# Moving dot products between the retrieval, plain and output stages of a hybrid decoder block

## The chip, the cores and the metric

The kernel runs on one core of one Trainium2 chip. The metric is the device time of one execution in microseconds (us), as the median of several runs. The engines are called here by their own names: TensorE (PE, with its weight loads PEld), VectorE (DVE), ScalarE (ACT), GpSimd (POOL) and SyncE (SP, which only issues DMAs).

## The reference, cut to what matters

The block takes 512 tokens of width 1024. After two norms and two token mixers comes a retrieval of experts, and that part is what the change touches:

```python
q = (xf @ w_query).reshape(t, PEER_HEADS, 2, HALF_QUERY)
scores = jnp.einsum('thpk,hpnk->thpn', q, sub_keys)
v1, i1 = lax.top_k(scores[:, :, 0], 16); v2, i2 = lax.top_k(scores[:, :, 1], 16)
best, pos = lax.top_k(all pairs v1 + v2, 16)          # per head
experts = e1 * 128 + e2                               # 8 heads x 16 = 128 per token
gates = softmax(best)
a = gelu(einsum('cd,ced->ce', xc, expert_u[experts])) * gates
out = einsum('ce,ced->cd', a, expert_v[experts])
```

There are 16384 experts, each with a row of u and a row of v of 1024 float32. At the end come the residual sum and a last norm.

## The kernel before, in words

**Two ways to do the experts.** For most tokens (384 less 16 of the last, the "dense" ones) the kernel doesn't gather. It multiplies all tokens with all of u: 128 tiles of 128 experts, in 32 steps of four tiles (line 1022, `u_tile`), keeps gelu of the result, and in the output stage multiplies it by a matrix of gates and by all of v, again 128 tiles (line 1092, `v_tile`). Every float32 product is done as three products of split numbers: a weight tile w_raw is loaded by SP, ACT rounds it to w_hi (line 581), VectorE subtracts to get w_lo (line 1142), and TensorE then needs both. There are four weight slots; ACT may overwrite slot b only when TensorE has done the tile four before.

The first 128 tokens go the other way. Each of their 128 experts is a gather of one row of u per token (POOL, line 530, 128 rows of 4 KB), and a **dot** on VectorE of that row with the token (`dot`, line 1507, a multiply with a sum, and a short read of the accumulator). Later comes a gather of the row of v and a multiply-add into out_tok (`v_row`, line 1694). 16 more dots (`dot_extra`, line 1514) serve the last 16 tokens, with other indices. So there are 144 dots (U_ROWS), then 128 rows of v. Both go through the same four row buffers in a fixed order; the gather of row q waits until the dot of row q - 4 is done.

**Where the dots stand.** VectorE's program is written out by hand, and the dots are filled in between its other work by counts. For each u tile VectorE also does the w_lo of the tile four further on (`u_split`, line 1391). The stages are:
- retrieval (lines 1546 to 1558): steps 1 to 11, four tiles each, while VectorE searches the best keys and decodes the indices; at every even step DOTS_TOPK dots follow the search.
- before the masks (lines 1570 to 1584, 1634 to 1646): twelve tiles, with DOTS_BEFORE dots. Between the last of them stand the first masks (`mask_keys`, `mask_gates`): matrices of 0 and 1 from which TensorE (line 1070) builds the matrix of gates in the rounds that follow. Mask n is for 16 tokens.
- six rounds (`dve_round`, line 1618) of two steps, with masks, nine dots a round.
- the plain steps 27 to 30 (line 1652): w_lo and DOTS_PLAIN dots per tile.
- the output stage (lines 1684 to 1718): for each v tile a_f (the gated activations, line 1675), w_lo, and a_lo (line 1681), with a_hi by ACT (line 839) between them. Behind the first four tiles stood one dot per tile until none was left. Then VectorE waits for ACT's gelu of all dots (line 859), which ACT does after group gelu_dots_at of four tiles, and from tile first_row on come the 128 rows of v, spread evenly up to tile 126. act_in (stored activations) and g_in (the matrix of gates) are loaded by SP between the weights. The last three tiles start together (line 1125).

The counts also place the extra 16 dots (EXTRA_FIRST), and with them the store and loads of their indices on POOL's queue (lines 539 to 549) and a wait on ACT (line 819).

Of the kernel before, what the change touches and what calls it, by code (L numbers as in the profile page):

```python
# [56 lines left out]
SLOTS = 4  # L57
# [23 lines left out]
U_ROWS = PAIRS + EXTRA  # L81
# [10 lines left out]
TOPK_STEPS = CHUNKS * PAIRS_OF_HEADS - 4  # L92
# [9 lines left out]
MASKS_PER_ROUND = TOKENS_PER_ROUND // MASKED  # L102
GATE_PARTS = 3

DOTS_TOPK = 2
DOTS_BEFORE = (1, 1, 1, 1, 1, 1, 1, 2, 1, 1, 1, 1)
DOTS_ROUND = (1, 1, 1, 1, 1, 1, 1, 2)
DOTS_PLAIN = (2, 2, 2, 2)
ROWS_V = (DOTS_TOPK * (TOPK_STEPS // 2 - 1) + sum(DOTS_BEFORE) + ROUNDS * sum(DOTS_ROUND)
          + (U_STEPS - 1 - PLAIN_AT) * sum(DOTS_PLAIN))  # L110
EXTRA_FIRST = DOTS_TOPK * (TOPK_STEPS // 2 - 1) + sum(DOTS_BEFORE)
EXTRA_END = EXTRA_FIRST + EXTRA
EXTRA_SHOWN = EXTRA_FIRST - sum(DOTS_BEFORE) + ROW_SLOTS
assert EXTRA_END <= EXTRA_FIRST + 2 * sum(DOTS_ROUND) and EXTRA == MASKED
KEPT_STEPS = 5
assert U_STEPS - KEPT_STEPS >= PLAIN_AT and KEPT_STEPS == 5
PIECE = 32
N_PIECES = DT // PIECE
BLOCK = 4
# [38 lines left out]
def u_row(q):  # L158

    if EXTRA_FIRST <= q < EXTRA_END:  # L160
        return True, q - EXTRA_FIRST
    return False, q if q < EXTRA_FIRST else q - EXTRA
# [51 lines left out]
def build(nc, x_t, params_d, w_in_d, pool_d, gate_d, w_out_d, query_d, keys_d, u_d, v_d, u_rows, gain_d, out_d,  # L214
          act_dram, g_dram, index_dram, extra_dram):
    ctx = ExitStack()
    with ctx:
# [98 lines left out]
                 for k, region in enumerate((g_build, MemoryMap(nc, masks_at)))]  # L316
        g_sb = g_build("g_sb", [P, 2, KEYS, PIECE])
        assert g_build.at <= peer.at
# [4 lines left out]
        xn_part = MemoryMap(nc, xn_at)  # L323
        g_in = [region(f"g_in{k}", [P, N_PIECES, E2_BLOCK, PIECE])
                for k, region in enumerate((v_part, xn_part))]
# [239 lines left out]
        def _(act):  # L565
# [281 lines left out]
                    split_weight(SLOTS * g + (AT_V + b), b, g + (AT_V // SLOTS + 1))  # L847
                    split_a(SLOTS * g + b, b)

            gelu_dots_at = (SLOTS + U_ROWS - ROWS_V) // SLOTS  # L850
            for g in range(1, gelu_dots_at + 1):
                v_group(g)

# [281 lines left out]
        def _(dve):  # L1135
# [3 lines left out]
            def split_weight(n, slot):  # L1139

                dve.wait_ge(hi_done, n + 1)
                dve.tensor_tensor(w_lo[:, slot, :], w_raw[:, slot, :], w_hi[:, slot, :].bitcast(F32),  # L1142
                                  ALU.subtract).then_inc(lo_done, 1)
# [247 lines left out]
            def u_split(step, b):  # L1391
                dve.wait_ge(act_ready, SLOTS * step + (b + 1))
                dve.sem_inc(bank_free[b], 1)
                split_weight(SLOTS * step + (AT_U + SLOTS + b), b)
# [122 lines left out]
            def u_dots(first, count):  # L1517

                for q in range(first, first + count):
                    kind, r = u_row(q)  # L1520
                    if q == EXTRA_FIRST:
                        dve.wait_ge(x_extra_ready, 2 * EXTRA_GROUPS)
                    (dot_extra if kind else dot)(r, q % ROW_SLOTS, q // ROW_SLOTS + 1)
# [21 lines left out]
            rows_done = 0  # L1545
            for n in range(1, TOPK_STEPS):
# [3 lines left out]
                if n % 2 == 0:  # L1550
                    search(chunk, i, at, [a, b, c, d])
                    if n == 2:
                        dve.wait_ge(x_tok_ready, 2)
                    u_dots(rows_done, DOTS_TOPK)
                    rows_done += DOTS_TOPK
                else:
# [13 lines left out]
            def before_masks(n):  # L1570

                first = rows_done + sum(DOTS_BEFORE[:n])
                u_split(TOPK_STEPS + n // SLOTS, n % SLOTS)
                u_dots(first, DOTS_BEFORE[n])
# [11 lines left out]
            def mask_keys(n, tokens, buffer):  # L1586

                shape = [P, MASKED // 2, KEYS, 2]
                keys = iota_key[:].unsqueeze(1).broadcast_to(shape)
                at = lambda tensor: tensor[:, tokens].rearrange("p (s x) -> p s x", x=2).unsqueeze(2).broadcast_to(shape)  # L1590
                dve.tensor_tensor(masks[buffer][:, GATE_PARTS], keys, at(e2_b), ALU.is_equal).then_inc(keys_masked, 1)
                dve.tensor_tensor(masks[buffer][:, 0], keys, at(e1_b), ALU.is_equal)

            def mask_gates(n, tokens, buffer):

                shape = [P, MASKED // 2, KEYS, 2]
                dve.wait_ge(keys_masked, n + 1)
                for k in range(GATE_PARTS):
                    gates = gate_b[:, k, tokens].rearrange("p (s x) -> p s x", x=2).unsqueeze(2).broadcast_to(shape)
                    last = dve.tensor_tensor(masks[buffer][:, 1 + k], masks[buffer][:, GATE_PARTS], gates, ALU.mult)  # L1600
                last.then_inc(masks_ready, 1)
# [39 lines left out]
            chain.did(dve.tensor_tensor(gate_b[:, 2, :], gate_rest[:], gate_b[:, 1, :], ALU.subtract))  # L1641
            chain.wait()
            mask_keys(0, slice(0, MASKED), 0)
            before_masks(2 * SLOTS + 2)
            mask_gates(0, slice(0, MASKED), 0)
            before_masks(2 * SLOTS + 3)

            rows_done += sum(DOTS_BEFORE)
            for s in range(ROUNDS):
# [2 lines left out]
            for step in range(PLAIN_AT, U_STEPS - 1):  # L1652
                for b in range(SLOTS):
                    u_split(step, b)
                    u_dots(rows_done, DOTS_PLAIN[b])
                    rows_done += DOTS_PLAIN[b]
            assert rows_done == ROWS_V


            def mask_a(g, b):  # L1660
# [12 lines left out]
                if m >= 2:  # L1673
                    dve.wait_ge(al_ready, m - 1)
                dve.tensor_tensor(a_f[:, b % 2, :].rearrange("p (c t) -> p c t", t=PIECE),  # L1675
                                  source.rearrange("p (c t) -> p c t", t=PIECE),
                                  g_in[g // BLOCK % 2][:, :, g % BLOCK * SLOTS + b, :], ALU.mult).then_inc(af_ready, 1)
# [11 lines left out]
            def v_row(r, slot, times):  # L1689

                dve.wait_ge(rows_loaded[slot], 16 * times)
                if r > 0:
                    dve.wait_ge(v_rows_used, r)
                dve.scalar_tensor_tensor(out_tok[:], rows[:, slot, :], dots[:, ds(r)], out_tok[:], ALU.mult, ALU.add  # L1694
                                         ).then_inc(v_rows_used, 1)

            def v_split(g, b):
                mask_a(g, b)
                split_weight(SLOTS * g + (AT_V + b), b)
                mask_lo(SLOTS * g + b, b)  # L1700


            dots_left = U_ROWS - ROWS_V
            first_row = SLOTS + dots_left + 2
            v_done = 0
            for m in range(SLOTS, KEYS):
                v_split(m // SLOTS, m % SLOTS)
                if m < SLOTS + dots_left:
                    u_dots(ROWS_V + m - SLOTS, 1)
                if m == first_row - 1:  # L1710

                    dve.wait_ge(tok_opened, 2)
                    dve.wait_ge(dots_gelu, 1)
                    chain.did(dve.tensor_tensor(dots[:], dots[:], flat(best), ALU.mult))
                    chain.wait()
                while m >= first_row and v_done < min(PAIRS, -(-PAIRS * (m - first_row + 1) // (KEYS - 1 - first_row))):
                    v_row(v_done, v_done % ROW_SLOTS, (U_ROWS + v_done) // ROW_SLOTS + 1)
                    v_done += 1
# [76 lines left out]
```

## Time and profile before

| | us |
|---|---|
| median of 3 runs (1655.5 to 1657.14) | 1656.54 |
| the profiled execution's own time | 1656.94 |
| its span, first to last instruction | 1655.1 |
| TensorE busy (matmuls) | 1635.4, 99% |
| VectorE busy | 1308.1, 79% |
| ScalarE busy | 686.3, 41% |
| GpSimd busy | 363.6, 22% |

All times in views are from the start of the span. Matmuls are pipelined: one starts while the one before still counts as busy, so short gaps of TensorE are seen better from the starts of its instructions than from the busy share. In a row of the timeline come the start, the time taken, the engine, the line, the operation, and in brackets the idle time of the engine ahead of it with what ended it. In a group of instructions, after the bar, come the time it was busy, the mean of one in ns, and the idle time of the engine just ahead of such instructions with what ended most of it. The granted clock of TensorE is at its full level (shown as 1.00, that is 2.4 GHz) in all the stretches that matter here.

### The profile page before, as it was taken

Reading aid. Unit: us, or ns where it says so; the run is one execution under the profiler, and the core shown is the slowest. Engines: PE = TensorE matmul, PEld = TensorE weight load, DVE = VectorE, ACT = ScalarE, POOL = GpSimd, SP = SyncE. Lnnn points to the kernel's source line nnn. Section 1 sums busy time; section 2 is a strip of 40 time slices with the busy share of each in tenths; the row PEclk is TensorE's granted clock in tenths of the full one; section 3 lists DMA queues with packets and bytes.
Section 4 is the critical chain, followed back from the end, with each engine's and each line's share of the span. In section 5 each row is a group of like instructions: output and inputs, shape, how many; then the busy total and the mean of one; then the engine's idle time right before and its main releaser. Section 6 shows DMA issues by size and latency. Waiting matters only on the chain.

```text
span 1655.1 us, 26018 instructions
## 1 busy us (share of the span) xinstructions
PE 1635.4 (99%) x8981; PEld 1447.8 (87%) x8981; DVE 1308.1 (79%) x2336; ACT 686.3 (41%) x921; POOL 363.6 (22%) x286
## 2 busy tenths in 40 slices
PE   9999999999999999999999999999999999999998
PEld 7888888888889999999999999988888888888886
DVE  6955633335549999998999998677887999999997
ACT  5322433334335333344666666433334333333334
POOL 0000000000000110013222222551221556554451
PEclk9999999999999999999999999999999999999999
DMA  4432322322322666569999999998999999999995
GB/s 166 128 101 92 123 98 92 101 92 99 108 83 87 217 222 208 191 216 342 323 339 336 331 336 338 389 369 292 324 366 346 359 415 410 415 412 393 416 381 199
DMA packets 126919, 424.34 MB, mean 256 GB/s; under 512 B 16384, under 2 KB 19472, under 8 KB 125200
## 3 DMA queue, kind: packets, MB, share of 16 engines
q1 hardware_dynamic: 75168, 232.85, 39.4%
q0 software_dynamic: 39264, 142.64, 23.2%
q10 hardware_dynamic: 12432, 48.26, 7.5%
q8 instruction: 17, 0.28, 0.1%
q14 instruction: 38, 0.31, 0.1%
HBM read 375.18 MB, written 48.51 MB: 256 GB/s over the span
## 4 chain that ended last, share of the span: by engine, by line
PE 62%; DVE 19%; DMA 11%; issue 7%; POOL 1%; ACT 0%; SPq 0%; DVEq 0%; POOLq 0%; ACTq 0%
PE bank L913 15%; PE bank L915 14%; PE bank L914 14%; DMA act_in<-act_dram 5%; PE bank L1088 4%; PE bank L1090 4%; PE bank L1089 4%; DVE w_lo L1142 4%; PE bank L1070 4%; DMA rows<-u_rows,expert 4%; DVE out_tok L1694 3%; DMA rows<-v,expert 2%; DVE a_f L1675 2%; DVE a_lo L1681 2%; DVE rows L1507 1%
## 5 line engine op out<-in xcount | busy, mean ns | idle before, releaser
L1142 DVE TENSOR_TENSOR w_lo<-w_raw,w_hi 128x1024 fp32r<-128x1024 f32 x347 | 423.9, 1222 | 153.3 <-ACT w_hi L581 152.1
L913 PE MATMUL bank<-xn_hi,w_hi 128*128 128x368 f32 (+1 forms) x1472 | 517.3, 351 | 7.6 <-DVE w_lo L1142 7.6
L914 PE MATMUL bank<-xn_lo,w_hi 128*128 128x368 f32 (+1 forms) x1472 | 510.9, 347 | 0.0
L915 PE MATMUL bank<-xn_hi,w_lo 128*128 128x368 f32 (+1 forms) x1472 | 510.8, 347 | 0.0
L581 ACT ACTIVATE w_hi<-w_raw 128x1024 fp32r<-128x1024 f32 x347 | 365.7, 1055 | 293.5 <-PE bank L1090 153.2
L530 POOL DMA_INDIRECT rows<-u_rows,expert x128 | 147.5, 1153 | 1013.0 <-DVE expert L1543 545.4
L1088 PE MATMUL bank<-w_hi,a_hi 128*128 128x512 f32 x768 | 299.0, 389 | 2.0 <-DVE a_lo L1681 2.0
L913 PEld LDWEIGHTS bank<-xn_hi,w_hi 128*128 128x128 f32 x1472 | 276.2, 188 | 27.3 <-issue 6.9
L1090 PE MATMUL bank<-w_hi,a_lo 128*128 128x512 f32 x768 | 298.8, 389 | 0.0
L1089 PE MATMUL bank<-w_lo,a_hi 128*128 128x512 f32 x768 | 298.8, 389 | 0.0
L914 PEld LDWEIGHTS bank<-xn_lo,w_hi 128*128 128x128 f32 x1472 | 276.4, 188 | 17.4 <-issue 0.2
L915 PEld LDWEIGHTS bank<-xn_hi,w_lo 128*128 128x128 f32 x1472 | 276.2, 188 | 17.6
L530 POOL DMA_INDIRECT rows<-v,expert x128 | 192.7, 1505 | 176.1 <-DVE out_tok L1694 147.0
L1507 DVE SCALAR_TENSOR_TENSOR rows<-rows,x_tok 128x1024 f32<-128x1024 f32 x128 | 155.3, 1221 | 22.4 <-DMA rows<-u_rows,expert 22.4
L1088 PEld LDWEIGHTS bank<-w_hi,a_hi 128*128 128x128 f32 x768 | 144.1, 188 | 32.7 <-DVE w_lo L1142 1.9
L1694 DVE SCALAR_TENSOR_TENSOR out_tok<-rows,dots,out_tok 128x1024 f32<-128x1024 f32 x128 | 164.1, 1282 | 9.8 <-DMA rows<-v,expert 6.9
L1090 PEld LDWEIGHTS bank<-w_hi,a_lo 128*128 128x128 f32 x768 | 144.1, 188 | 29.9
L1089 PEld LDWEIGHTS bank<-w_lo,a_hi 128*128 128x128 f32 x768 | 144.2, 188 | 29.7
L738 ACT ACTIVATE act_out<-bank 128x368 f32<-128x368 f32 x112 | 53.6, 478 | 245.3 <-PE bank L915 242.9
L839 ACT ACTIVATE a_hi<-a_f 128x384 fp32r<-128x384 f32 x128 | 66.7, 521 | 179.7 <-DVE a_f L1675 179.6
L752 ACT ACTIVATE g_sb<-bank 128x512 f32<-128x512 f32 x96 | 101.3, 1171 | 2.9 <-issue 2.5
L1600 DVE TENSOR_TENSOR masks<-masks,gate_b 128x2048 bf16<-128x2048 bf16 x72 | 83.9, 1222 | 0.0
(222 smaller groups left out, 1445.9 us busy)
## 6 DMA issues: line engine op xcount, KB each, us to landing
w_raw<-u SPq DMA_DIRECT2D x128, 512.0 KB, 4.6
w_raw<-v SPq DMA_DIRECT2D x128, 512.0 KB, 6.8
g_dram<-g_sb ACTq DMA_DIRECT2D x12, 2048.0 KB, 9.7
g_in<-g_dram SPq DMA_DIRECT2D x84, 256.0 KB, 8.9
act_dram<-act_out ACTq DMA_DIRECT2D x54, 384.0 KB, 5.3
act_in<-act_dram SPq DMA_DIRECT2D x54, 384.0 KB, 7.7
w_raw<-gate SPq DMA_DIRECT2D x32, 512.0 KB, 3.2
w_raw<-w_in SPq DMA_DIRECT2D x31, 512.0 KB, 3.3
```

The lines of the kernel that those rows point to most:

```text
L530: pool.indirect_dma_start(out=rows[:, slot, :], out_offset=None, in_=table.rearrange("a p d -> (a p) d"), in_offset=bass.IndirectOffsetOnA ...
L581: act.activation(w_hi[:, slot, :], w_raw[:, slot, :], ACT.Copy).then_inc(hi_done, 1)
L752: act.activation(g_sb[:, k, :, t:t + TOKENS_PER_GROUP].rearrange("p e t -> p t e"), bank[4 + q % SLOTS][:].rearrange("p (t e) -> p t e", e ...
L913: pe.matmul(out, hi, x_hi, start=k == 0, stop=False)
L914: pe.matmul(out, hi, x_lo, start=False, stop=False)
L915: last = pe.matmul(out, lo, x_hi, start=False, stop=k == NB - 1)
L1088: pe.matmul(out, a_h, v_hi, start=first, stop=False)
L1089: pe.matmul(out, a_h, v_lo, start=False, stop=False)
L1090: return pe.matmul(out, a_l, v_hi, start=False, stop=final)
L1142: dve.tensor_tensor(w_lo[:, slot, :], w_raw[:, slot, :], w_hi[:, slot, :].bitcast(F32), ALU.subtract).then_inc(lo_done, 1)
L1507: dve.scalar_tensor_tensor(rows[:, slot, :], rows[:, slot, :], 1.0, x_tok[:], ALU.mult, ALU.mult, accum_out=dots[:, ds(r)]).then_inc(rows_ ...
L1694: dve.scalar_tensor_tensor(out_tok[:], rows[:, slot, :], dots[:, ds(r)], out_tok[:], ALU.mult, ALU.add).then_inc(v_rows_used, 1)
```

## The change

One dot instead of two at each even step of the retrieval, seven instead of eight in a plain step, and the two dots that stood between and behind the first masks now both stand behind them. The nine dots that are left over go to the output stage: there are 44 there instead of 35, in 30 tiles instead of 35, alternately one and two (DOT_TILES, `dots_at`). The gelu of the dots on ACT comes after group 8 instead of 9, and the first row of v at tile 37 instead of 41.

```diff
-DOTS_TOPK = 2
+DOTS_TOPK = 1
 DOTS_BEFORE = (1, 1, 1, 1, 1, 1, 1, 2, 1, 1, 1, 1)
 DOTS_ROUND = (1, 1, 1, 1, 1, 1, 1, 2)
-DOTS_PLAIN = (2, 2, 2, 2)
+DOTS_PLAIN = (2, 2, 1, 2)
...
+DOTS_LEFT = U_ROWS - ROWS_V
+DOT_TILES = -(-2 * DOTS_LEFT // 3)
+GELU_GROUP = (SLOTS + DOT_TILES - 1) // SLOTS
...
-            gelu_dots_at = (SLOTS + U_ROWS - ROWS_V) // SLOTS
+            gelu_dots_at = GELU_GROUP
...
             mask_keys(0, slice(0, MASKED), 0)
-            before_masks(2 * SLOTS + 2)
+            u_split(TOPK_STEPS + 2, 2)
             mask_gates(0, slice(0, MASKED), 0)
-            before_masks(2 * SLOTS + 3)
+            u_split(TOPK_STEPS + 2, 3)
+            u_dots(rows_done + sum(DOTS_BEFORE[:2 * SLOTS + 2]), sum(DOTS_BEFORE[2 * SLOTS + 2:]))
...
-            dots_left = U_ROWS - ROWS_V
-            first_row = SLOTS + dots_left + 2
+            dots_at = lambda tiles: min(DOTS_LEFT, 3 * tiles // 2)
+            first_row = SLOTS * (GELU_GROUP + 1) + 1
             v_done = 0
             for m in range(SLOTS, KEYS):
                 v_split(m // SLOTS, m % SLOTS)
-                if m < SLOTS + dots_left:
-                    u_dots(ROWS_V + m - SLOTS, 1)
+                done = dots_at(m - SLOTS)
+                u_dots(ROWS_V + done, dots_at(m - SLOTS + 1) - done)
```

## Rows read from the trace of the kernel before

**Rows 1.** Stretches: retrieval, rounds, plain, output (three parts); busy us, clock, DMA, GB/s.
```profile
core 0: us, PE busy (x) PEld busy (x) DVE busy (x) ACT busy (x) POOL busy (x), PEclk, DMA share, GB/s
571.80:704.90 133.10, 129.00 (x770) 127.79 (x768) 127.37 (x504) 46.79 (x66) 8.31 (x8) 1.00 0.61 205
...
776.50:1036.60 260.10, 260.10 (x2285) 253.38 (x2282) 249.83 (x278) 163.15 (x191) 64.66 (x54) 1.00 0.93 330
1036.60:1117.80 81.20, 77.33 (x458) 75.76 (x457) 58.91 (x84) 30.02 (x53) 43.68 (x34) 1.00 1.00 380
1117.80:1288.00 170.20, 170.20 (x783) 142.05 (x784) 133.38 (x200) 63.97 (x90) 35.99 (x38) 1.00 0.92 330
1288.00:1577.00 289.00, 289.00 (x1276) 239.30 (x1276) 273.04 (x313) 108.41 (x141) 157.93 (x105) 1.00 1.02 406
1577.00:1636.70 59.70, 58.23 (x257) 47.87 (x256) 58.88 (x69) 23.07 (x31) 28.38 (x19) 1.00 0.87 334
```

**Rows 2.** Timeline of TensorE: first matmul of step 3 and of step 11.
```profile
571.83 0.33 PE L913 MATMUL bank<-xn_hi,w_hi 128*128 128x368 f32 x1
...
704.93 0.43 PE L913 MATMUL bank<-xn_hi,w_hi 128*128 128x368 f32 x1 [1.21 <-DVE w_lo L1142]
```

**Rows 3.** Timelines of TensorE and VectorE around the first two masks.
```profile
773.86 0.33 PE L915 MATMUL bank<-xn_hi,w_lo 128*128 128x368 f32 x1
775.16 0.34 PE L1070 MATMUL bank<-masks 128*128 128x128 bf16 x3 [0.97 <-DVE masks L1600]
...
781.97 0.41 PE L913 MATMUL bank<-xn_hi,w_hi 128*128 128x368 f32 x1
...
771.53 3.49 DVE L1600 TENSOR_TENSOR masks<-masks,gate_b 128x2048 bf16<-128x2048 bf16 x3
...
781.77 3.50 DVE L1600 TENSOR_TENSOR masks<-masks,gate_b 128x2048 bf16<-128x2048 bf16 x3
```

**Rows 4.** Timeline of VectorE: two dots of step 10 and what follows.
```profile
713.21 1.22 DVE L1507 SCALAR_TENSOR_TENSOR rows<-rows,x_tok 128x1024 f32<-128x1024 f32 x1
...
715.50 0.87 DVE L1406 MAX8 top_v<-scores 128x8 f32<-128x128 f32 x4
```

**Rows 5.** Timeline of TensorE: first matmul of tile 27.1, and of v tile 0.
```profile
1036.60 0.33 PE L913 MATMUL bank<-xn_hi,w_hi 128*128 128x368 f32 x1
...
1117.76 0.47 PE L1088 MATMUL bank<-w_hi,a_hi 128*128 128x512 f32 x1 [0.44 <-DVE a_lo L1681]
```

**Rows 6.** Groups of instructions, VectorE, plain steps (1039.7 to 1115.4 us).
```profile
L1507 DVE SCALAR_TENSOR_TENSOR rows<-rows,x_tok 128x1024 f32<-128x1024 f32 x32 | 39.0, 1223 | 19.9 <-DMA rows<-u_rows,expert 19.9
```

**Rows 7.** Groups, VectorE and ACT, output tiles with dots (1136 to 1275 us).
```profile
L1142 DVE TENSOR_TENSOR w_lo<-w_raw,w_hi 128x1024 fp32r<-128x1024 f32 x34 | 41.7, 1226 | 26.2 <-ACT w_hi L581 26.2
L1507 DVE SCALAR_TENSOR_TENSOR rows<-rows,x_tok 128x1024 f32<-128x1024 f32 x34 | 41.4, 1219 | 0.0
L1681 DVE TENSOR_TENSOR a_lo<-a_f,a_hi 128x384 fp32r<-128x384 f32 x35 | 19.3, 552 | 0.0
...
L581 ACT ACTIVATE w_hi<-w_raw 128x1024 fp32r<-128x1024 f32 x34 | 36.1, 1060 | 88.6 <-PE bank L1090 88.6
```

**Rows 8.** Timeline of VectorE: a tile with one row of v, then with two.
```profile
1604.13 0.55 DVE L1675 TENSOR_TENSOR a_f<-act_in,g_in 128x384 f32<-128x384 f32 x1
...
1607.40 0.55 DVE L1675 TENSOR_TENSOR a_f<-act_in,g_in 128x384 f32<-128x384 f32 x1
...
1612.06 0.55 DVE L1675 TENSOR_TENSOR a_f<-act_in,g_in 128x384 f32<-128x384 f32 x1
```

**Rows 9.** Groups, VectorE, long stretch of the output stage (1289 to 1577 us).
```profile
L1694 DVE SCALAR_TENSOR_TENSOR out_tok<-rows,dots,out_tok 128x1024 f32<-128x1024 f32 x103 | 132.0, 1282 | 8.9 <-DMA rows<-v,expert 6.9
...
L1675 DVE TENSOR_TENSOR a_f<-act_in,g_in 128x384 f32<-128x384 f32 x70 | 38.8, 554 | 6.6 <-DMA act_in<-act_dram 6.5
```

**Rows 10.** Timeline of TensorE: the last three tiles' start.
```profile
1634.84 0.39 PE L1090 MATMUL bank<-w_hi,a_lo 128*128 128x512 f32 x1
1636.76 0.47 PE L1088 MATMUL bank<-w_hi,a_hi 128*128 128x512 f32 x1 [1.53 <-DVE a_lo L1681]
```

**Rows 11.** DMA issues: KB each where given, median us from issue to landing.
```profile
rows<-v,expert POOLq DMA_INDIRECT x128, 7.9
```

## The prediction

> **What bounds it now.** I read the table of stretches first [rows 1]: TensorE is busy in 129.0 of 133.1 us of the retrieval stretch, 77.3 of 81.2 us of the plain steps and 58.2 of 59.7 us at the end, and in all of the rounds and most of the output stage. So TensorE sets the time, and only its gaps can be won. A busy share hides small gaps (its matmuls overlap), so I then read the timeline of TensorE by the starts of its tiles. An undisturbed u tile has 24 matmuls, about 0.167 us apart, and takes 4.00 us.
>
> Retrieval: from the first tile of step 3 to that of step 11 there are 32 tiles, 128.0 us at that pace; the two starts lie 133.10 us apart [rows 2]. 5.1 us are lost, in four gaps one pair of steps (8 tiles) apart, each ended by VectorE's w_lo. VectorE is nearly full there (127.4 of 133.1 us, the rest being small bubbles in its chain).
>
> First masks: the last matmul of the tile ahead of them starts at 773.86, so the first mask product could start at 774.03; it starts at 775.16, after VectorE's masks [rows 3]. 1.13 us are lost.
>
> Plain steps: from 1036.60 to the first output tile at 1117.76 there are 19 tiles, 76.0 us; 81.16 passed, so 5.16 us are lost [rows 5]. VectorE waits there 19.9 us for gathered rows: its 32 dots take 75.7 us, 2.37 us each, about twice their own time [rows 6].
>
> End: the last three tiles start together and wait for the last a_lo; 1634.84 plus the usual pitch of 0.23 would be 1635.07, it is 1636.76: 1.69 us lost [rows 10]. Over all 13 us of gaps in TensorE touch the change.
>
> **The change, part by part.** Sums are made against the profiled execution, 1656.94 us with a span of 1655.1; the median of the runs is 0.40 lower.
>
> Retrieval: one dot less at each of steps 2, 4, 6, 8 and 10. Two dots in a row occupy VectorE from 713.21 to 715.50, so one is worth 1.145 us [rows 4]. Four of the five lie before the gap at step 11: the w_lo that ends it comes 4.58 us earlier. TensorE without gaps would gain 5.1, so it stays bound by VectorE by a hair (about 0.5 us left) and gains 4.58. Were the gaps all VectorE's it could gain 5.1, were they ACT's nothing; VectorE's w_lo ends each of them, and I take 4.6.
>
> First masks: the dot between key masks and gate masks goes behind them, with its accumulator read and its gather on POOL. That alone brings the masks 1.145 us forward, against the 1.13 us lost. VectorE also arrives earlier relative to TensorE: it gained five dots by then (5.73 us) where TensorE gained 4.58, though part of this it will spend waiting for ACT's w_hi, which follows TensorE; between 0 and 1.15 us, and I take 0.4 because waits on ACT lie in that stretch. The masks are then ready about 0.4 to 0.5 us before they are needed. TensorE made up 0.09 us behind the old gap, so the gain is 1.0.
>
> What is late next is mask 1. From the end of the first gate masks (771.53 plus 3.49) to the end of the second (781.77 plus 3.50) VectorE took 10.25 us [rows 3]; with both moved dots between them, where one was, it takes 11.4. TensorE wants mask 1 after the tile that starts at 781.97, so at 785.97, 10.81 after 775.16. With 0.45 us in hand at mask 0, mask 1 is late by 0.1; the bounds of the line before make this 0 to 0.6. I take 0.1. On POOL's queue the gathers that follow these two dots go out later too; they feed dots of the rounds, behind mask 1 in VectorE's order, so nothing waits for them at this place.
>
> The indices: the first extra row moves from number 23 to 18, and with it the index store and loads on POOL's queue and ACT's wait before round 3. They stay at the same places of VectorE's order, so cost nothing.
>
> Plain steps: 28 dots for 32. Up to the last w_lo four dots fewer stand in VectorE's way. If rows go on arriving one in 2.37 us, that is 9.5 us, more than the 5.16 lost; if only VectorE's own time counted, 4.58. DMA is full here (share 1.00, 380 GB/s) [rows 1], which with fewer rows in about the same time per byte stays so. I take 5.0, between 4.58 and 5.16, nearer the upper because the wait is for rows.
>
> Output stage, dots: 44 in 30 tiles instead of 35 in 35, two in every other tile. A tile with one dot leaves VectorE idle 0.77 us (26.2 over 34), waiting for ACT, so it is as far ahead as the four weight slots allow: three tiles, 12.2 us, less w_hi 1.06, w_lo 1.23 and a_lo 0.55, about 9 us [rows 7]. TensorE's tile takes 18 times 0.227, 4.08 us; VectorE's then 3.31 with one dot and 4.46 with two, 3.85 on average. Free, as long as rows come every 2.78 us; the cover is 0.23 us a tile and that lead. Nine more gathers on POOL and nine more transfers of 0.524 MB (512 KB) lie here, and the last slots of the u rows pass to the v rows five tiles earlier.
>
> Output stage, rows of v: 128 in 90 tiles rather than 86, starting four tiles earlier. Tiles with one and two rows take VectorE 3.27 and 4.66 us [rows 8], on average 3.95 before (1.488 rows) and 3.86 after (1.422). In the 70 tiles of the long stretch it waited 8.9 us for rows and 6.6 for act_in [rows 9], so it fell behind by 70 times (3.95 minus 4.08), plus 15.5, that is 6.4 us. After: 70 times (3.86 minus 4.08) plus 15.5 is 0. Starting from the same lead, it comes to the end far more than 1.69 us earlier, so that gap closes: 1.7. If the waits grow by all that was saved, 0.
>
> The gelu of the dots and the opening of out_tok on ACT come one group of four tiles earlier with the same order around them; VectorE's wait for it stands behind the same ACT work, so nothing.
>
> Sum: 4.6 + 1.0 - 0.1 + 5.0 + 1.7 = 12.2 us, so 1644.7 for a profiled execution and 1644.3 for the median.
>
> **Rivals.** First, the transfers pace the output stage. Its first part moves 330 GB/s; going from 35 rows in 143 us to 44 in 122 adds 0.114 rows a us of 0.524 MB, about 60 GB/s, near the 406 of the long stretch, where the DMA share is 1.02 [rows 1]. There VectorE lost 6.4 us in 70 tiles; at that rate the 30 dot tiles lose 2.7. If later waits also eat what fewer rows save, VectorE is 1.69 plus 2.7 us late at the end, and the sum is 10.5 minus 2.7, 7.8: 1648.7. For it speaks the share, against it that fewer rows also mean fewer bytes there, and that dots waited for no row in the first part (idle 0.0) [rows 7].
>
> Second, the transfers have a lower ceiling there. The first part moves its 330 GB/s at a share of 0.92; if a share of 1.00 is its end, that is 359 GB/s. At 390 GB/s wanted, the 122 us of the dot tiles would become 122 times 390/359, 10.6 us more, which takes back nearly all: 12.2 minus 10.6 leaves 1.6, so 1654.9, no change. The stretches at 380 and 406 GB/s speak against it [rows 1].
>
> The Trainium skill (DMA: Bandwidth & Descriptors, section Where 436 GB/s comes from) holds that transfers between HBM and SBUF are bound by about 358 GB/s a core. By that rule this second rival would decide, with 10.9 us in place of 10.6; the 406 GB/s measured in the long stretch of this trace disagree with it.
>
> Third, the dots cost where they land what they saved: nine times 1.145 is 10.3 us, giving 1654.6. That is the change not doing what it says. That the output stage is full of work for VectorE is true of its later part, but not of the tiles with dots [rows 7].
>
> Fourth, slower: the four row buffers turn over too slowly in the 30 dot tiles. Four rows may take 4 times 2.78, 11.1 us from dot to dot of a buffer. A turn is the landing (7.9 us median for rows of v [rows 11]), the dot of 1.2 and the step from dot to next issue, for which 2.0 are left. Each us above 11.1 costs 0.25 us a row, 11 us over 44 rows. The 9 us that VectorE is ahead and the 10.5 won before must be used up, so it decides from a turn of 12.9 us, that is landings 1.8 us beyond what fits; at 13.5 it would be 26.4 minus 19.5, 6.9 slower: 1663.4. The plain steps, with DMA as full, turn a buffer in 4 times 2.37, 9.5 us [rows 6], which speaks against it.
>
> **How the numbers follow.** Forecast 0.80, first rival 0.12, second 0.03, third 0.02, slower 0.03. The range reaches down to all gaps closed with the half us left in retrieval (13.4) and a run low by 0.4, 1642.8, and up to the first rival, 1648.8. A measurement of this kernel tells 0.2%, 3.3 us, from no change. Faster takes forecast and first rival, 0.92; same the second and third, 0.05; slower 0.03.
>
> **What would show it.** The starts of step 3 and step 11 should lie 128.5 us apart; the first mask product should follow its tile without a gap and the second be late by 0.1; 19 tiles up to the first output tile should take 76.0 to 76.6 us; the last three tiles should start without a wait. VectorE's wait for rows in the plain steps should fall well below 19.9 us. I am wrong if w_lo of later tiles ends gaps inside the output stage, if the last gap grows, or if ACT's w_hi holds VectorE back in retrieval.

## The result, and the profile after

The changed kernel takes 1643.01 us (median of 4, 1642.88 to 1644.11), beside 1656.84 for the kernel before on the same chip (4 runs, 1655.5 to 1659.95): a ratio of 0.9914, interval 0.9898 to 0.9930. The profiled execution took 1643.03 us, with a span of 1641.2. That is 13.91 less than the profiled execution before; the prediction's sum was 12.2.

The stretches come first, cut at the same places of the program as in [rows 1] (busy us of each engine, granted clock, DMA share, GB/s):

```profile
core 0: us, PE busy (x) PEld busy (x) DVE busy (x) ACT busy (x) POOL busy (x), PEclk, DMA share, GB/s
570.80:699.10 128.30, 128.28 (x770) 127.90 (x768) 122.69 (x496) 45.65 (x64) 3.75 (x4) 1.00 0.59 196
...
1029.70:1105.80 76.10, 76.10 (x459) 76.10 (x458) 58.26 (x82) 31.90 (x57) 34.03 (x30) 1.00 1.00 393
1105.80:1276.00 170.20, 170.20 (x785) 142.15 (x784) 145.85 (x218) 64.61 (x85) 72.79 (x52) 1.00 0.95 362
1276.00:1563.00 287.00, 287.00 (x1268) 237.65 (x1267) 271.59 (x311) 109.61 (x141) 143.70 (x101) 1.00 1.02 408
1563.00:1622.90 59.90, 59.90 (x266) 49.61 (x265) 55.35 (x65) 24.37 (x34) 24.21 (x17) 1.00 0.82 302
```

TensorE is busy from end to end of each. VectorE has some 5 us less work in retrieval and 12 us more in the first output stretch, where the dots went. The timeline of TensorE has the starts that answer to [rows 2, 3, 5, 10] (first tile of step 3 and of step 11, the matmul ahead of the first mask product and that product, that of the second mask, called mask 1, tile 27.1, which is the second tile of step 27, v tile 0, the last three tiles):

```profile
570.88 0.33 PE L916 MATMUL bank<-xn_hi,w_hi 128*128 128x368 f32 x1
...
699.16 0.43 PE L916 MATMUL bank<-xn_hi,w_hi 128*128 128x368 f32 x1
...
768.08 0.32 PE L918 MATMUL bank<-xn_hi,w_lo 128*128 128x368 f32 x1
768.24 0.52 PE L1073 MATMUL bank<-masks 128*128 128x128 bf16 x6
...
779.20 0.41 PE L1073 MATMUL bank<-masks 128*128 128x128 bf16 x4
...
1029.76 0.33 PE L916 MATMUL bank<-xn_hi,w_hi 128*128 128x368 f32 x1
...
1105.76 0.39 PE L1091 MATMUL bank<-w_hi,a_hi 128*128 128x512 f32 x1
...
1622.93 0.39 PE L1091 MATMUL bank<-w_hi,a_hi 128*128 128x512 f32 x1
```

None of these rows has a wait in brackets. For mask 1 the kernel before has this row:

```profile
786.05 0.35 PE L1070 MATMUL bank<-masks 128*128 128x128 bf16 x3
```

Step 3 to step 11 takes 128.28 us, 4.82 less than before; the 19 tiles up to v tile 0 take 76.00, 5.16 less. Subtracting each start from its partner before shows how the gain grows: 0.95 at step 3 already, 5.77 at step 11, 6.92 at mask 0, 6.85 at mask 1, 6.84 at tile 27.1, 12.00 at v tile 0, 13.83 at the last three tiles. So 0.95 us were won before the first line that the change touches. The waits of TensorE over the whole span (us in total, times, longest) are few, all of them in the start-up:

```profile
PE bank L916 <- DVE u_lo L1191: 2.1, 1, 2.1
PE bank L938 <- POOL p_pad L521: 1.0, 1, 1.0
PE bank L916 <- DVE w_lo L1195: 0.5, 1, 0.5
```

The chain of work that ended last is 99% TensorE's. What remains of VectorE's lateness is 0.28 us in retrieval and 0.06 at mask 1. No run here was faster than the changed kernel.

### The profile page after: what moved, and what is told of

Its sections match the earlier page's. It is cut to its first block, busy times and chain, and to the rows that moved or that the text cites. A ratio compares the mean times of both kernels' runs of the same rounds, so it can differ in the third digit from the quotient of the medians.

```text
span 1641.2 us, 26025 instructions
## 1 busy us (share of the span) xinstructions
PE 1631.5 (99%) x8981; PEld 1446.5 (88%) x8981; DVE 1309.0 (80%) x2336; ACT 690.0 (42%) x921; POOL 367.6 (22%) x286
## 4 chain that ended last, share of the span: by engine, by line
PE 99%; DMA 0%; DVE 0%; ACT 0%; SPq 0%; issue 0%; ACTq 0%
PE bank L916 20%; PE bank L918 20%; PE bank L917 20%; PE bank L1093 11%; PE bank L1091 11%; PE bank L1092 11%; PE bank L1073 4%; PE bank L982 1%; DMA w_raw<-w_in 0%; PE bank L1107 0%; PE bank L963 0%; PE bank L961 0%; PE bank L962 0%; DVE u_lo L1191 0%; PE bank L1033 0%; PE bank L934 0%
## 5 line engine op out<-in xcount | busy, mean ns | idle before, releaser
L533 POOL DMA_INDIRECT rows<-u_rows,expert x128 | 157.7, 1232 | 976.2 <-DVE expert L1546 544.4
L533 POOL DMA_INDIRECT rows<-v,expert x128 | 185.9, 1452 | 192.5 <-DVE out_tok L1698 176.1
```

The costliest lines, as they stand in the source:

```text
L533: pool.indirect_dma_start(out=rows[:, slot, :], out_offset=None, in_=table.rearrange("a p d -> (a p) d"), in_offset=bass.IndirectOffsetOnA ...
```

## The experiments

The table sets the runs beside each other. The middle columns are differences between starts in one trace of each kernel: step 3 to step 11; the 19 tiles up to v tile 0; v tile 0 to the last three tiles; from there to the last matmul. The last column is the median of the runs (their number). The rows come from five sets of runs, on more than one chip, in which the kernel before had medians of 1656.84, 1656.69, 1657.03, 1656.90 and 1658.34 us; so small differences between medians of different sets mean nothing, and the ratios below are to the kernel before in the same set.

| kernel | retrieval | plain | output | last tiles | median us |
|---|---|---|---|---|---|
| before | 133.10 | 81.16 | 519.00 | 12.10 | 1656.84 (4) |
| before, again | 133.02 | 81.88 | 521.60 | 14.99 | 1657.98 (12) |
| before, masks alone | 133.05 | 79.63 | 519.57 | 12.12 | 1656.60 (12) |
| before, 3 dots in 2 tiles alone | 133.07 | 84.60 | 517.32 | 12.01 | 1654.68 (11) |
| before, plain steps alone | 133.08 | 76.00 | 529.87 | 14.58 | 1664.21 (6) |
| before, retrieval alone | 128.32 | 78.84 | 532.59 | 13.97 | 1663.29 (5) |
| after | 128.28 | 76.00 | 517.17 | 12.01 | 1643.01 (4) |
| after, again | 128.26 | 76.00 | 517.17 | 12.01 | 1642.82 (5) |
| after, retrieval undone | 133.05 | 76.00 | 517.17 | 12.01 | 1648.03 (4) |
| after, plain steps undone | 128.26 | 81.55 | 517.34 | 12.01 | 1648.27 (4) |
| after, masks undone | 128.26 | 76.00 | 517.17 | 12.01 | 1643.63 (5) |
| after, one dot a tile | 128.34 | 76.00 | 543.99 | 14.75 | 1672.95 (4) |
| after, three row buffers | 128.29 | 88.28 | 585.92 | 13.63 | 1728.08 (4) |

**Both kernels again**, without an edit.

> The changed kernel again, unaltered. Theory (start-up clock): of the 13.85 us between the two profiles 12.9 are the change's (4.8 retrieval, 1.1 masks, 5.2 plain steps, 1.8 end) and 0.95 belong to the start, where one profile shows the granted clock at half for some 3 us; this differs from execution to execution whichever kernel runs. Then single executions of one kernel lie about 1 us apart in groups, and the medians of the two kernels differ by 12.5 to 14.5. Rival: the 0.95 us is the change's, then every execution of the changed kernel has the full clock from 12.3 to 15.5 us and the kernel before never.

> The kernel before again, unaltered. Theory: about 1655.8 with the full clock at the start and about 1 us more where it is halved (granted clock 0.998 in place of 0.999 over the span), so a spread over 1 us needs a second source: waits for gathered rows, in the plain steps and behind the last a_lo. Then the starts of this profile differ from the first profile of this kernel there, by tenths of a us or more, and agree elsewhere. Rival: the spread comes from the clock alone, and the two profiles agree in every stretch but those in which the clock fell.

The medians are 1642.82 and, in another set of runs, 1657.98 (1654.84 to 1662.61). In the set of the changed kernel the one before had 1656.69 (9 runs), so 13.87 lie between them. The 0.95 us arise at the granted clock of the start: one stretch of it, in the first profile of before, in that of after, and in that of after with the masks undone, whose start is the same program:

```profile
12.30:15.50 3.20, 3.20 (x8) 2.55 (x9) 3.20 (x5) 3.20 (x6) 0.00 (x0) 0.52 0.74 300
```

```profile
12.30:15.50 3.20, 3.05 (x13) 2.40 (x14) 3.20 (x6) 3.20 (x5) 0.00 (x0) 1.00 0.80 312
```

```profile
12.30:15.50 3.20, 3.14 (x9) 2.48 (x10) 3.20 (x6) 3.20 (x6) 0.00 (x0) 0.65 0.76 302
```

The granted clock (third number from the end) was 0.52, 1.00 and 0.65, so about half the clock for all or part of it, and 8, 13 and 9 matmuls got through. The third is a changed kernel with the low clock, and the kernel before, run again, had the full one:

```profile
12.30:15.50 3.20, 3.20 (x14) 2.47 (x15) 3.20 (x6) 3.20 (x6) 0.00 (x0) 1.00 0.75 298
```

So either clock comes with either kernel, and the rival, which had it the same way in every execution, falls. Whether the low clock is as frequent in both is open: it stood in four of the six profiles of kernels made from before, and in two of the nine made from after.

But the kernel before has a larger spread of its own, as expected. In the table its plain steps vary, in the four profiles in which neither they nor the retrieval were changed, from 79.63 to 84.60, and its output stage and last tiles from 519.00 to 521.60 and 12.10 to 14.99 (the three without the new packing). The waits of TensorE in the second profile, and the timeline at its last wait, show the second part:

```profile
PE bank L913 <- DVE w_lo L1142: 6.8, 9, 1.4
PE bank L1088 <- DVE a_lo L1681: 5.8, 2, 4.1
```

```profile
1634.51 0.39 PE L1090 MATMUL bank<-w_hi,a_lo 128*128 128x512 f32 x1
1639.01 0.77 PE L1088 MATMUL bank<-w_hi,a_hi 128*128 128x512 f32 x1 [4.12 <-DVE a_lo L1681]
1639.58 0.63 PE L1089 MATMUL bank<-w_lo,a_hi 128*128 128x512 f32 x1
1640.00 0.63 PE L1090 MATMUL bank<-w_hi,a_lo 128*128 128x512 f32 x1
```

Where the first profile waited 1.53 us [rows 10], this one waited 4.12, and behind it the matmuls follow each other in 0.43 us instead of 0.23. The stretches around it (same columns as above) give the clock:

```profile
1632.00:1634.70 2.70, 2.70 (x13) 2.06 (x11) 2.70 (x4) 0.91 (x3) 0.00 (x0) 1.00 0.06 26
1639.00:1645.10 6.10, 6.09 (x14) 4.77 (x15) 2.23 (x6) 2.44 (x9) 0.00 (x0) 0.50 0.23 86
1645.40:1650.00 4.60, 4.60 (x22) 3.82 (x21) 2.22 (x6) 1.58 (x5) 0.00 (x0) 1.00 0.02 5
```

14 matmuls ran at 0.50. The last tiles took 14.99 us instead of 12.10. And VectorE was later: it waited longer ahead of rows of v in the long stretch than the 8.9 us of [rows 9]:

```profile
L1694 DVE SCALAR_TENSOR_TENSOR out_tok<-rows,dots,out_tok 128x1024 f32<-128x1024 f32 x103 | 132.0, 1281 | 12.1 <-DMA rows<-v,expert 10.6
```

**One part undone at a time**, in the changed kernel.

The retrieval:

```diff
-DOTS_TOPK = 1
+DOTS_TOPK = 2
```

> The changed kernel with the retrieval part alone undone (two dots a pair of steps again, 39 dots left in 26 tiles of the output stage). Theory: VectorE's dots alone make the gaps there. From the first tile of step 3 to that of step 11 133.1 us again in place of 128.3, and 4.8 to 5.3 us more in all: 1647.8 to 1648.3. Rival: the five dots cost their time elsewhere (1.145 each, 5.7 us); then nothing in all, 1643.0.

The plain steps:

```diff
-DOTS_PLAIN = (2, 2, 1, 2)
+DOTS_PLAIN = (2, 2, 2, 2)
```

> The changed kernel with eight dots a plain step again (40 left, in 27 tiles). Theory: rows arrive one in 2.37 us there, so the 19 tiles up to the first output tile take 81.2 us in place of 76.0 and the whole 5.2 more: 1648.2. Rival: only VectorE's own time of the four dots counts, 4.6 us: 1647.6; or the lead that the retrieval part gave carries through, and less than 4 us come back.

The first masks:

```diff
-            u_split(TOPK_STEPS + 2, 2)
+            before_masks(2 * SLOTS + 2)
             mask_gates(0, slice(0, MASKED), 0)
-            u_split(TOPK_STEPS + 2, 3)
-            u_dots(rows_done + sum(DOTS_BEFORE[:2 * SLOTS + 2]), sum(DOTS_BEFORE[2 * SLOTS + 2:]))
+            before_masks(2 * SLOTS + 3)
```

> The changed kernel with the old order of dots and first masks. Theory: the masks were 0.56 us early, one dot of 1.145 us ahead of them makes mask 0 late by 0.6, and mask 1 comes in time (0.06 us back): about 0.5 us more, 1643.5, which the trace tells and the times hardly. So most of the mask gain was already given by the retrieval part. Rival: the masks part stands alone with its 1.1 us: 1644.1.

Against 1642.82, the three cost 5.21, 5.45 and 0.81 us. The first two give their gaps back at the place, 133.05 and 81.55, and the output stage stays where it was (517.17 and 517.34): the dots cost nothing in the output tiles. With the masks undone TensorE waits for the first mask again:

```profile
769.22 0.32 PE L918 MATMUL bank<-xn_hi,w_lo 128*128 128x368 f32 x1
770.11 0.40 PE L1073 MATMUL bank<-masks 128*128 128x128 bf16 x4 [0.57 <-DVE masks L1603]
```

0.57 us, not the 0.97 of [rows 3]: with the retrieval part VectorE comes 0.4 us earlier here, so the two parts overlap. From step 11 to mask 0 the masks part is worth 0.73 us in the changed kernel and 1.01 by itself. Up to tile 27.1, with what mask 1 takes or gives back, it is 0.64 and 0.53.

**One part alone**, in the kernel before. The masks, with the lines of the change between mask_keys and the rounds:

> The kernel before with only the new order of dots and first masks. Theory: the first mask product starts without its gap of 1.13 us, the masks being ready just in time (0.0 to 0.1 late); VectorE then takes 11.4 us to the end of the second gate masks where TensorE leaves 10.8, so mask 1 is late by about 0.6: 0.5 us won in all, 1656.2. Rival: mask 1 is in time and 1.1 is won.

The packing, with the lines of the change from DOTS_LEFT to GELU_GROUP, gelu_dots_at, first_row and dots_at, but the old counts:

> The kernel before with 3 dots in 2 tiles of the output stage alone (35 dots in 24 tiles, rows of v in 98 tiles). Theory: VectorE has room in the dot tiles, and the rows of v spread over 12 tiles more, 1.31 a tile, so VectorE keeps its lead and the gap of 1.7 us at the end closes: 1655.0 by the same start. Nothing else moves. Rival: dots two a tile wait for rows (first rival of the prediction), TensorE gets gaps ended by w_lo before tile 30 and the time is not lower.

The plain steps:

```diff
-DOTS_PLAIN = (2, 2, 2, 2)
+DOTS_PLAIN = (2, 2, 1, 2)
```

> The kernel before with seven dots a plain step alone (39 dots left, one a tile in 39 tiles). Theory: the 19 tiles up to the first output tile take 76.0 to 76.6 us in place of 81.2; at the end VectorE has four row tiles fewer (128 rows in 82 tiles, 1.56 a tile, 4.05 us for TensorE's 4.08) and falls behind by the waits, so the gap at the last a_lo grows by several us and takes much or all back: 1652 to 1657. Rival: the end gap stays near 1.7 us, and the whole 5.2 is won: 1651.5.

The retrieval, with one dot a tile in the output stage as before:

```diff
-DOTS_TOPK = 2
+DOTS_TOPK = 1
...
+DOT_TILES = DOTS_LEFT
...
+            dots_at = lambda tiles: min(DOTS_LEFT, tiles)
```

> The kernel before with one dot a pair of retrieval steps alone (40 dots left, one a tile, 128 rows of v in 81 tiles, 1.58 a tile). Theory: step 3 to step 11 takes 128.3 us (4.8 won), the first masks gain some of their 1.1 with it, the plain steps keep their gaps, and the output stage loses 12 to 16 us as with seven dots a plain step alone: 1662 to 1668. Rival: VectorE keeps its lead, 1652.

The masks alone: the first mask product comes 1.01 us earlier behind step 11, and mask 1 gives 0.49 back (a wait of 0.33 in place of none). The 0.5 us that remain are too small for the times, whose ratio is 0.9999 (0.9989 to 1.0010). The packing of three dots in two tiles alone: 0.9977 (0.9966 to 0.9988). The last gap is gone (517.32), although the plain steps of the profiled execution were the slowest of all.

The plain steps alone and the retrieval alone are the surprise in size: each wins its place, and each is slower than the kernel before (1.0036, 1.0022 to 1.0050; and 1.0038, 1.0023 to 1.0052). 4 or 5 more dots, one a tile, push the first row of v back to tile 45, and 128 rows then fall into 82 tiles (in both: the 81 expected above is wrong). TensorE's waits with the plain steps alone, and VectorE's group of v rows in the long stretch:

```profile
PE bank L1088 <- DVE a_lo L1681: 10.3, 6, 6.7
PE bank L913 <- DVE w_lo L1142: 4.1, 4, 1.4
```

```profile
L1694 DVE SCALAR_TENSOR_TENSOR out_tok<-rows,dots,out_tok 128x1024 f32<-128x1024 f32 x104 | 133.2, 1281 | 15.7 <-DMA rows<-v,expert 13.7
```

VectorE stood idle 15.7 us ahead of rows of v, 13.7 of it for their transfers. Its lead, the time from the end of a tile's a_lo to TensorE's start of that tile, was 9.2 us while it still did dots and was gone by tile 95. TensorE waited 6.7 us at the end, again with a low granted clock behind the wait (0.50 from 1641.9 to 1646.0 us; 14.58 us for the last tiles). I had put the plain steps alone at 1652 to 1657, counting with the row waits of [rows 9]; 1664.21 was measured, in a set in which the kernel before had 1658.34.

**The packing undone**, in the changed kernel.

```diff
-DOT_TILES = -(-2 * DOTS_LEFT // 3)
+DOT_TILES = DOTS_LEFT
...
-            dots_at = lambda tiles: min(DOTS_LEFT, 3 * tiles // 2)
+            dots_at = lambda tiles: min(DOTS_LEFT, tiles)
```

> The changed kernel with one dot a tile in the output stage (44 dots in 44 tiles, 128 rows of v in 78 tiles, 1.64 a tile). Theory: VectorE needs 3.27 plus 0.64 times 1.39, 4.16 us a tile there against 4.08 of TensorE, and waits for rows besides; the kernel before with seven dots a plain step alone had 1.56 a tile and lost 12.7 us in the output stage and 2.6 at a lower clock behind the last wait. By 0.11 us a tile more, 78 tiles add 8.6: some 24 us over the changed kernel, 1667, between 1657 and 1670. Retrieval and plain steps keep what they won. Rival: only the last gap grows, by under 5 us: 1648.

1672.95 us, 30 above the changed kernel and 1.0100 (1.0083 to 1.0117) times the kernel before; the size is 3 us beyond my upper end. All of TensorE's new waits are for VectorE in the output stage:

```profile
PE bank L1091 <- DVE a_lo L1685: 21.0, 15, 6.8
```

So the same dots, moved away from the same places, make the kernel slower by 1% with one dot a tile and faster by 0.9% with three in two tiles. Without the packing the other parts lose.

**A wait put in at the end**, in the changed kernel, four and seven times. Nothing reads x_tok any more there.

```diff
+                for _ in range(LATE if SLOTS * g + b == KEYS - 1 else 0):
+                    chain.did(dve.tensor_tensor(x_tok[:, 0:512], x_tok[:, 0:512], x_tok[:, 0:512], ALU.subtract))
+                    chain.wait()
                 mask_lo(SLOTS * g + b, b)
```

> The changed kernel with four idle subtractions of 128x512 on VectorE ahead of the last a_lo, about 3.0 us. The last a_lo came 1.10 us early, so the last three tiles start 1.9 us late. Theory: a wait of this length leaves the granted clock alone, as the 1.5 us in the first profile of the kernel before did: 1.9 us more, 1644.8. Rival: any wait there lowers the clock: 1647.5.

> The changed kernel with seven idle subtractions of 128x512 on VectorE ahead of the last a_lo, about 5.4 us, so that the last three tiles start 4.3 us late. Theory: behind a wait of this length TensorE runs at half the clock for some 15 matmuls, as in the second profile of the kernel before (0.43 us a matmul for 0.23), so 2.9 us come on top: 1650.1. Rival: that fall of the clock had another cause, and 4.3 us are all: 1647.2.

The medians are 1645.58 (1644.73 to 1646.36) and 1650.10 (1648.49 to 1651.08). With four the wait was 1.80 us in the profile, the granted clock 1.00 behind it and the last tiles took 12.12 us. That was the fastest of the four executions; two others were 1.4 and 1.6 us longer, and no profile shows where. With seven, the timeline of TensorE:

```profile
1626.77 0.47 PE L1092 MATMUL bank<-w_hi,a_hi 128*128 128x512 f32 x1 [3.98 <-DVE a_lo L1686]
1627.08 0.40 PE L1093 MATMUL bank<-w_lo,a_hi 128*128 128x512 f32 x1
1627.31 0.39 PE L1094 MATMUL bank<-w_hi,a_lo 128*128 128x512 f32 x1
1627.54 0.40 PE L1092 MATMUL bank<-w_hi,a_hi 128*128 128x512 f32 x1
1627.77 0.54 PE L1093 MATMUL bank<-w_lo,a_hi 128*128 128x512 f32 x1
1628.12 0.63 PE L1094 MATMUL bank<-w_hi,a_lo 128*128 128x512 f32 x1
```

After four fast matmuls the pitch goes to about 0.42; from 1627.8 to 1631.1, for 9 matmuls where some 15 were expected, the granted clock was 0.51. The last tiles took 13.74 us, 1.7 more than undisturbed, and this was the fastest of five executions. By the median the kernel is 7.3 us over 1642.82, where the late start makes 4.1 (521.31 less 517.17 us). So a wait of about 4 us here costs its length and some 2 to 3 us on top. The Trainium skill (TensorE: Matmul & The Clock Gate, section HAM oscillation — how this bites in real kernels) says that waits for data can send the clock down, so that the work behind starts slow. This trace agrees that the clock falls, after 3.98 us and not after 1.80, though the first four matmuls behind the wait still ran fast.

**Fewer row buffers**, in the changed kernel.

```diff
-ROW_SLOTS = 4
+ROW_SLOTS = 3
...
-        rows = rest("rows", [P, ROW_SLOTS, D])
+        rows = rest("rows", [P, ROW_SLOTS + 1, D])
```

> The changed kernel with three row buffers in use in place of four (the memory of the fourth stays reserved). Theory: in the plain steps the kernel before takes one row in 2.37 us because a buffer turns in 4 times that, 9.5 us from dot to dot (landing, dot, next issue); with three buffers a row then comes every 3.17 us, 28 of them take 88.7 us, and the 19 tiles up to the first output tile take 86 to 90 us in place of 76.0. The tiles with three dots in two, 2.78 us a row, and the rows of v then wait too, and the output stage loses as well: 1660 or more. Rival: the bytes set the pace of 2.37 us (DMA share 1.00), then landings shorten with fewer rows in flight, the 19 tiles stay at 76 to 78 us and the total within 5 us: 1643 to 1648.

The 19 tiles took 88.28 us, the whole 1728.08. VectorE's dots in the plain steps (group; idle time behind the second bar):

```profile
L1510 DVE SCALAR_TENSOR_TENSOR rows<-rows,x_tok 128x1024 f32<-128x1024 f32 x29 | 35.4, 1224 | 31.8 <-DMA rows<-u_rows,expert 31.8
```

Over TensorE's 19 tiles that is 28 rows in 88.28 us, 3.15 each. VectorE's starts of these 28 dots lie 3.03 us apart on average, those of the 32 in the kernel before 2.41: 1.26 times as far, where the turn of a buffer alone would make it 1.33 and the bytes alone 1.00. So the turn sets most of the pace. It isn't quite fixed: from dot to dot of a buffer passed 9.7 us (median) with four and 8.8 with three, while the stretch moved 380 and 330 GB/s.

## Why the prediction was right in its steps and a little low in its gain

**Retrieval.** 4.6 forecast, 4.82 in the trace, 5.21 by undoing it. TensorE stays bound there by 0.28 us, where 0.5 was expected. Right.

**First masks.** Ready 0.56 us early (VectorE's gate masks end at 767.68, wanted at 768.24), where 0.4 to 0.5 was expected; the gain is 1.15 for a forecast 1.0. Mask 1 late by 0.06 where I said 0.1. Right. The experiments add that the retrieval part alone gives 0.43 of it.

**Plain steps.** 5.0 forecast, 5.16 in the trace: all gaps closed. VectorE's wait for rows fell to 14.7 us from 19.9 [rows 6] and holds up nobody:

```profile
L1510 DVE SCALAR_TENSOR_TENSOR rows<-rows,x_tok 128x1024 f32<-128x1024 f32 x28 | 34.3, 1226 | 14.7 <-DMA rows<-u_rows,expert 14.7
```

Rows came no faster: the starts of these 28 dots lie 2.43 us apart on average, those of the 32 before 2.41. Four fewer are needed, which is what the upper bound of this term assumed.

**Output stage.** Forecast free, and no wait of TensorE appears in it. The group of dots in the tiles with dots, to be held against [rows 7], and the two groups that answer to [rows 9]:

```profile
L1510 DVE SCALAR_TENSOR_TENSOR rows<-rows,x_tok 128x1024 f32<-128x1024 f32 x41 | 49.7, 1220 | 6.0 <-DMA rows<-u_rows,expert 5.9
L1145 DVE TENSOR_TENSOR w_lo<-w_raw,w_hi 128x1024 fp32r<-128x1024 f32 x30 | 36.6, 1220 | 3.4 <-ACT w_hi L584 3.3
```

```profile
L1698 DVE SCALAR_TENSOR_TENSOR out_tok<-rows,dots,out_tok 128x1024 f32<-128x1024 f32 x101 | 129.4, 1281 | 4.2 <-DMA rows<-v,expert 1.0 <-DVE out_tok L1698 0.5
...
L1679 DVE TENSOR_TENSOR a_f<-act_in,g_in 128x384 f32<-128x384 f32 x70 | 38.6, 552 | 1.6 <-DMA act_in<-act_dram 1.6
```

The dots wait 6.0 us for rows where I had none, and part of that comes out of VectorE's lead: it falls from 9.2 us to 6.76 at tile 22, and is back at 9.2 by tile 35. Further on the idle time ahead of rows of v and of a_f fell from 15.5 us to 5.8, so the lead holds to the end.

**End.** 1.7 forecast, 1.83 at the start of the last three tiles, with 0.09 more behind it.

**The failed step** is the one with which the sum began: "Sums are made against the profiled execution, 1656.94 us with a span of 1655.1". Each gap had the price that it had in that one execution, and the start of that execution had no term at all. The terms together came out 0.8 us low (13.0 for 12.2: 0.2 in retrieval, 0.15 in the masks, 0.16 in the plain steps, 0.13 in the last gap, 0.09 behind it). The rest, 0.95, is the start, at a granted clock of 0.52; the clock wasn't full in every stretch that matters, as I had it ahead of the prediction.

The lower end, "all gaps closed with the half us left in retrieval (13.4) and a run low by 0.4", took the gaps to be fixed and the spread to be a few tenths. By the prediction's own gaps (5.1, 1.13, 5.16 and 1.69) all closed are 13.1, not 13.4. And they are not fixed. In the four profiles with plain steps and retrieval as before, whose programs are the same up to there but for the order at the masks, the plain steps lost between 3.6 and 8.6 us (79.63 and 84.60 less 76.00). In the three of them without the new packing the last wait cost between 1.7 and 4.3, and behind a long one the clock up to 2.9 more. All of that the change removes, so how much it wins depends on the executions that it is held against: 13.83 and 13.87 in the two sets in which both kernels ran. The 31 runs of before on another chip, where the changed kernel didn't run, had a median of 1658.34, 15.5 above 1642.82.

The forecast median, 1644.3, was 1.3 above the measured one, and as a ratio to the median known beforehand (0.9914 times 1656.54, 1642.3) the result lies half a microsecond under the range.

**The rivals.** The transfers don't pace the output stage: the first 170 us moved 362 GB/s and the long stretch 408, without a wait of TensorE. One step of this first rival did come: VectorE lost 2.4 us of its lead in the dot tiles, where the rival had put 2.7 (they moved 382 GB/s at a DMA share of 0.98, from 1122 to 1245 us). What did not come is that the later waits ate up what fewer rows a tile save. The lower ceiling of 359 GB/s, the second rival, falls by the 408. The Trainium skill (DMA: Bandwidth & Descriptors, section Where 436 GB/s comes from) has transfers between HBM and SBUF bound by about 358 GB/s. The 408 contradict it. The Trainium skill (HBM Reference, section Specifications (TRN2)) has a core that streams alone well above that share. The 408 agree with that. That dots cost their time where they land is refuted for the packed form by undoing the parts, at an unchanged output stage. The slower one, buffers that turn too slowly, did not come about with four; with three it is real. What I had not listed as the slower side is what the single parts showed: rows of v squeezed into fewer tiles. The prediction's term for rows of v rested on the fact that the change does the opposite (90 tiles instead of 86).

## What to carry to other kernels

A move of work pays where the place it lands in has room, and that room is counted in what is pushed aside there as well: here the dots cost nothing, but rows of v pushed from 86 tiles into 82 cost more than the 5 us won. Read a gap's price, and the clock from the first instruction on, in more than one execution before a range is set, above all where the gap ends in a wait for gathered data; a gap that closes takes its spread with it. And a stage with few buffers for gathers is tested by taking one away: if the pace falls nearly in that proportion, the turn of the buffers is the limit.

## What the runs showed of the hardware that I had not expected

A single long wait near the end costs more than its length: after 3.98 and 4.12 us TensorE ran at a granted clock of 0.51 and 0.50 for part of the rest, 1.7 and 2.9 us more, while after 1.53 and 1.80 us it kept 1.00. At the start the same instructions had 0.52, 0.65 or 1.00 from 12.3 to 15.5 us, whichever kernel ran, worth about a microsecond. And with the gaps go most of the differences between executions: 12 runs of before lay within 7.8 us, 9 of after within 1.5.
